# Two top-k rounds moved behind the halo rows' mask, one scaling moved from VectorE to ScalarE, index products over 128 rows, another warm-up

## The edit

Four edits. First, of the five top-k rounds that stood between the halo queries' blocks and the halo mask, three are left there; the two others stand behind the scaling's place and the low part, so that the 32 rounds stay 32. Second, the scaling of `hp` by the reciprocal leaves DVE (L1501) and becomes an activation on ACT, behind the cast of chunk C_V + 1. Third, the second product of the index dots takes all 128 rows of `iq_st` and `ik_lo`; `hdots` does the same with `iqb_st` in both products, so that the tile `iqb_hi`, its zeroing on POOL and its six copies on DVE (L1421) go. Fourth, after the 15 warm-up products come 16 more on a new float32r tile `warm`, which POOL fills ahead of `ones`, and PE and ACT wait for both.

```diff
-            pe.wait_ge(ones_set, 1)
+            pe.wait_ge(ones_set, 2)
             for n in range(WARM_UP):
                 T.matmul(psum("ssq")[:, 0:P], ones[:], ones[:], start=True, stop=True)
+            for n in range(8):
+                T.matmul(psum("ssq")[:, 0:P], warm[:, 0:P], warm[:, 0:P], start=True, stop=True)
+            for n in range(4):
+                T.matmul(psum("ssq")[:, 0:2 * NQ], warm[:, 0:P], warm[:, 0:2 * NQ], start=True, stop=True)
+                T.matmul(psum("ssq")[:, 0:NQ], warm[:, 0:P], warm[:, 0:NQ], start=True, stop=True)
...
-                    last = T.matmul(psum(name)[:, cols], iq_st[r, p, a, 2:NQ], ik_lo[r, cols], start=False, stop=True)
+                    last = T.matmul(psum(name)[:, cols], iq_st[:, p, a, 2:NQ], ik_lo[:, cols], start=False, stop=True)
...
-                        last = T.matmul(psum("hdots")[:, cols], iqb_hi[:], ik_lo[:, cols], start=False, stop=True)
+                        last = T.matmul(psum("hdots")[:, cols], iqb_st[:], ik_lo[:, cols], start=False, stop=True)
...
                 if j == 1:
                     hi_upto(C_V + 1)
+                    act.wait_ge(hrecip_done, 1)
+                    A.activation(hp[0:HQ], hp[0:HQ], ACT.Copy, scale=recips[0:HQ, NH:NH + 1]).then_inc(hprobs_done, 1)
...
+            G.memset(warm[:].bitcast(f32), 1.0).then_inc(ones_set, 1)
             G.memset(ones[:], 1.0).then_inc(ones_set, 1)
...
-            dve.wait_ge(blocks_zero, 2)
-            for a, rows in enumerate((slice(0, HD), slice(HD, P))):
-                for c in range(0, HR, ROW):
-                    V.tensor_copy(iqb_hi[rows, c:c + HQ].rearrange("p (q r a) -> p q r a", q=2, a=2)[:, :, :, a],
-                                  iq_st[rows, :, a, 0:2].rearrange("p r q -> p q r")).then_inc(iq_blocks_done, 1)
...
-            topk_rounds(13, 18)
+            topk_rounds(13, 16)
...
-            topk_rounds(18, 19)
+            topk_rounds(16, 17)
             dve.wait_ge(hexp_done, 1)
             step(hrecip_done, V.reciprocal(recips[0:HQ, NH:NH + 1], sums[0:HQ, NH:NH + 1]))
-            V.tensor_scalar(hp[0:HQ], hp[0:HQ], recips[0:HQ, NH:NH + 1], None, ALU.mult).then_inc(hprobs_done, 1)
-            topk_rounds(19, 20)
+            topk_rounds(17, 19)
...
-            topk_rounds(20, ROUNDS)
+            topk_rounds(19, ROUNDS)
```

More of the change, by code:

```diff
@@ L237, in build @@
     iqb_st = at("iqb_st", [P], f32r, CV + 8 * KB)
-    iqb_hi = at("iqb_hi", [P], f32r, CV + 8 * KB + 512)
     s_bc = at("s_bc", [2, S], f32, CV + 8 * KB)
@@ L289, in build @@
     cv = own("cv", [CT, NQ], f32, mg_at)
+    warm = own("warm", [2 * NQ], f32r, mg_at)
     v7_f = own("v7_f", [ST, HD], f32, mg_at + 4 * CT * NQ)
@@ L620, in index_dots @@
                 name, p, a = ("dots", hh), hh // 2, hh % 2
-                r = slice(HD * a, HD * a + HD)
                 take(name)
@@ L645, in last_dots @@
                     take("hdots")
-                    pe.wait_ge(iq_blocks_done, 9)
+                    pe.wait_ge(iq_blocks_done, 3)
                     for cols in HALVES:
                         T.matmul(psum("hdots")[:, cols], iqb_st[:], ik_hi[:, cols], start=True, stop=False)
-                        last = T.matmul(psum("hdots")[:, cols], iqb_hi[:], ik_lo[:, cols], start=False, stop=True)
+                        last = T.matmul(psum("hdots")[:, cols], iqb_st[:], ik_lo[:, cols], start=False, stop=True)
                     ends(last, "hdots")
@@ L885, in sqrt @@
                 A.activation(dst, src, ACT.Sqrt).then_inc(sqrt_done, 1)
-            act.wait_ge(ones_set, 1)
+            act.wait_ge(ones_set, 2)
             A.activation(small[:, 40:41], ones[:, 0:1], ACT.Sqrt).then_inc(table_ready, 1)
@@ L1175, in _ @@
             wait_output(pool, "ssq")
-            G.memset(iqb_hi[:].bitcast(f32), 0.0).then_inc(blocks_zero, 1)
             G.memset(iqb_st[:].bitcast(f32), 0.0).then_inc(blocks_zero, 1)
@@ L1187, in _ @@
             lo_upto(C_KEY[2])
-            pool.wait_ge(blocks_zero, 2)
+            pool.wait_ge(blocks_zero, 1)
             wait_evacuated(pool, "iq")
```

## What the kernel has to compute

```python
dots = einsum('bqhd,bsd->bqhs', iqb, ikf)              # 8 index heads of 64
score = einsum('bqhs,bqh->bqs', relu(dots), iwb)
score = where(causal, score, -inf)
top_val, top_idx = top_k(score, 256)                   # 256 keys of each query
logits = einsum('bqhd,bqkhd->bqhk', qb, k_sel) * scale
p = softmax(logits)
out = einsum('bqhk,bqkhd->bqhd', p, v_sel)
...
merged = g_a * branch_a + g_c * branch_c               # attention and convolution branch
h = h + merged @ w_o
h = h + (silu(gt) * val) @ w_down                      # gt, val: width-3 causal convolution of rmsnorm(h) @ w_up
```

## Baseline

| | us |
|---|---|
| median of 3 runs | 386.37 |
| lowest and highest of them | 385.68, 422.51 |
| span of the profiled execution (slowest core, core 7) | 385.7 |
| spans of its 8 cores | 379.9 to 385.7 |
| PE busy | 363.6 (94%) |
| DVE busy | 287.3 (74%) |
| ACT busy | 155.1 (40%) |
| POOL busy | 118.2 (31%) |

### One profiled run, no edit

How to read it: one execution, slowest core, us unless ns; L and a number is a source line. 1 busy time by engine, 2 the same in 40 slices (tenths; PEclk the granted TensorE clock), 3 DMA queues, 4 the chain that set the end, 5 groups by cost and what they waited for, 6 DMA issues and landing times.

```text
span 385.7 us, 6269 instructions; the slowest of 8 cores (379.9 to 385.7 us)
## 1 busy us (share of the span) xinstructions
PE 363.6 (94%) x2487; PEld 330.7 (86%) x2487; DVE 287.3 (74%) x519; ACT 155.1 (40%) x235; POOL 118.2 (31%) x96
## 2 busy tenths in 40 slices
PE   5996999999999998599999999999999999999894
PEld 5784897578999997599997889999999999999783
DVE  1689165888999999999944788321876788885984
ACT  3791144764273413320047877123202212218721
POOL 0045005244799962560037000012200020103920
PEclk9799699999999999579999999999999999999999
DMA  6973103803899993103235932589999999668901
GB/s 189 333 264 117 46 7 122 255 3 69 243 354 348 332 321 108 56 0 110 109 109 150 331 107 72 158 275 335 341 322 330 341 344 331 227 240 249 321 11 55
DMA packets 22961, 77.47 MB, mean 201 GB/s; under 512 B 2706, under 2 KB 4370, under 8 KB 22804
## 3 DMA queue, kind: packets, MB, share of 16 engines
q1 hardware_dynamic: 21600, 73.64, 57.9%
q10 hardware_dynamic: 1332, 3.42, 3.3%
HBM read 74.16 MB, written 0.53 MB: 194 GB/s over the span
## 4 chain that ended last, share of the span: by engine, by line
PE 63%; DVE 27%; ACT 4%; DMA 3%; issue 1%; SPq 1%; DVEq 0%
PE pair L517 31%; PE pair L507 7%; PE pair L508 7%; PE pair L509 7%; DVE score L1440 6%; DVE top L1439 5%; DVE w_lo L428 4%; DMA x_in<-xT_dram 3%; DVE rank_out L1460 2%; PE pair L754 2%; PE pair L767 2%; DVE sq L1356 2%; DVE rank_out L1462 1%; PE pair L628 1%; PE pair L745 1%
## 5 line engine op out<-in xcount | busy, mean ns | idle before, releaser
L517 PE MATMUL pair<-hg,w_raw 128*128 128x130 f32 x704 | 79.1, 274 | 0.0
L517 PEld LDWEIGHTS pair<-hg,w_raw 128*128 128x128 f32 x704 | 78.9, 190 | 0.0
L428 POOL TENSOR_TENSOR w_lo<-w_raw,w_hi 128x1024 fp32r<-128x1024 f32 x14 | 37.6, 2692 | 104.0 <-ACT w_hi L881 104.0
L517 PE MATMUL pair<-xo,w_raw 128*128 128x130 f32 (+1 forms) x576 | 66.4, 276 | 0.0
L517 PEld LDWEIGHTS pair<-xo,w_raw 128*128 128x128 f32 x576 | 65.3, 191 | 0.6 <-issue 0.5
L1439 DVE MAX8 top<-score 128x8 f32<-128x1024 f32 x32 | 39.2, 1225 | 0.9
L1440 DVE MATCH_REPLACE8 score<-top,score 128x1024 f32<-128x1024 f32 x32 | 38.7, 1209 | 0.0
L507 PE MATMUL pair<-xg,w_hi 128*128 128x512 f32 x80 | 33.9, 423 | 3.9 <-DVE xg L1351 3.9
L428 DVE TENSOR_TENSOR w_lo<-w_raw,w_hi 128x1024 fp32r<-128x1024 f32 (+1 forms) x18 | 30.3, 1724 | 7.7 <-ACT w_hi L881 7.7
L881 ACT CAST w_hi<-w_raw 128x1024 fp32r<-128x1024 f32 (+1 forms) x32 | 31.6, 1020 | 7.2 <-DMA w_raw<-wts_dram 7.2
L508 PE MATMUL pair<-xg,w_hi 128*128 128x512 f32 x80 | 32.9, 412 | 0.0
(11 more groups left out here) (241 smaller groups left out, 645.5 us busy)
## 6 DMA issues: line engine op xcount, KB each, us to landing
w_raw<-wts_dram SPq DMA_DIRECT2D x128, 512.0 KB, 8.6
x_in<-xT_dram SPq DMA_DIRECT2D x8, 512.0 KB, 12.9
k_st<-k_lo ACTq DMA_DIRECT2D x8, 256.0 KB, 7.5
s_bc<-hs_dram ACTq DMA_DIRECT2D x1, 1024.0 KB, 7.8
x_res<-xT_dram SPq DMA_DIRECT2D x8, 65.0 KB, 3.6
cbias<-cbias_dram SPq DMA_DIRECT2D x1, 512.0 KB, 18.4
gfin<-gfin_dram SPq DMA_DIRECT2D x1, 512.0 KB, 8.8
out_dram<-result SPq DMA_DIRECT2D x2, 256.0 KB, 2.1
```

The lines of the kernel that those rows point to most:

```text
L428: who.tensor_tensor(w_lo[s][:, b], w_raw[s][:, b], w_hi[s][:, b].bitcast(f32), ALU.subtract).then_inc(w_lo_done[lo_engine(c)], 1)
L517: last = T.matmul(out, w_raw[s][:, first_block + k], x[:, k, cols], start=k == 0, stop=k == blocks - 1)
```

## A guess before measuring

PE was taken to hold 63% of the chain and DVE 27%, with waits between them. The span sum 385.7 - 13.2 + 0.9 = 373.4 us gave a median of 374.1 us, range 371.5 to 378.5.

## Measured

Run time went down by 2.7%.

The changed kernel takes 375.75 us (median of 4 executions, 374.64 to 376.63) against 386.09 us for the kernel before (median of 4 with the ones shown above; three of them took 385.68 to 386.37, one 422.51). The ratio is 0.9726, 95% interval 0.9705 to 0.9748: faster by 2.7%. Predicted were 374.1 us in a range of 371.5 to 378.5. Some executions (27 of 58 of the kernels with the longer warm-up, 2 of 82 of those with the warm-up of before) had two or more cores 6 to 47 us later than the others, at a granted clock of 0.92 or less, and are left out of every ratio and mean, and of every median but the 386.09.

What follows compares the result with a forecast made beforehand.

Steps and rivals of the forecast that it cites:

- Index dots, -3.2: Eight index-dot heads: with 128 rows throughout, each takes 0.91 instead of 1.33 us, saving 3.2 us.
- Rival A: Index dots: the rows of a product don't matter, so 3.2 us stay: 377.3 us; chance 0.06.
- Waits, -4.8: Halo part: PE's waits for the maximum and the scaled hp shrink from 5.43 to 0.65 us, saving 4.8.
- co 3, -2.0: Halo part: co 3 runs at the full clock, 1.84 instead of 3.83 us, giving back 2.0 us.
- Rival E: Halo part: change does nothing, the wait moving on to hpt in full; chance 0.06 together with an unlucky slowest core.
- rival C: ACT's scaling of hp comes late behind the cast of C_V + 1; 3 us late: about 380 us; chance 0.08.
- The values' clock, -2.8: Value products: 16 that ran at the low clock save 0.17 us each, 2.8 us.
- Rival D: Clock falls at a gap ahead of the values and stays low through them, up to 407 us; chance 0.02.
- DVE at s 0, slack 1.45 with PE last: At s 0: DVE's slack shrinks from 8.65 to 1.45 us, and PE still comes last.
- rival B: DVE becomes the last at s 0 or at the maximum; three us less make 375.7 us; chance 0.12.
- Warm-up, +0.9: Kernel start: 16 added products make the first products run at full clock, gaining nothing and costing 0.9 us.
- From span to median, +0.7: Whole kernel: the runs' median, 386.37 us, lies 0.7 us above the slowest core's 385.7 us span; added at the end.

Runs made afterwards that it cites:

- the first run with added products: Kernel before with 28 unread products at the end of co 2 and 12 ahead of hpt: 386.2 us, ratio 0.999.

## Afterwards

### Why the prediction came out, and where it did not

**Index dots, -3.2.** The mechanism is shown: 1.33 to 0.94 us a head, the rows alone worth 3 us at the end. The step that failed is "PE is busy without a gap from there to 152.7, so its hscore, q, gates, hl and co come 3.2 us earlier". From iw to co 0 core 7 gained 2.3: hs came 3.0 us earlier, and 0.63 were then lost to a weight chunk for which core 7 did not wait before. I had not looked at the loads in between. It did no harm at hpt, since DVE, not PE, set that. Rival A falls.

**Waits, -4.8, co 3, -2.0, hpt, -0.4.** Measured -7.5 together for -7.2. L1496 came at 145.90 (forecast 145.5), the reciprocal at 150.86 (150.7), ACT's scaling took 1.15 us, hpt started at 152.34 (152.0). But the terms are not separate, as I had them: the first run with added products gave co 3 its full clock back and hpt did not move. So "That gives co 3 back 2.0 us" failed as a gain of its own. On all cores hpt follows L1496, by 8.06 us before and 6.44 after. The number held because I had taken hpt's own time, 152.0, from DVE's chain. The right sum is: L1496 7.8 us earlier behind iw (3.0 through hs and 5.2 through two rounds, less 0.3), and 1.6 by the scaling on ACT. It comes to nearly the same number as mine. Rival E falls, and so does rival C: ACT had done the cast of C_V + 1 before the reciprocal was there, and the scaling waited 0.19 us for it. A late load does show itself at a place next to the one that C named: the cast of C_V, not C_V + 1, holds ACT's copy of `hmask`.

**The values' clock, -2.8.** Measured -2.8 on core 7 and -2.1 in the mean of the cores (41.4 to 39.3), and shown by itself (39.0 us on all cores with the idle filled and DVE's chain as before). I had gone by idles of 3.7 and 3.9 us; 1.98 us stood ahead of the low clock on four cores of six. Rival D falls: no core with up to 1.65 us of idle ahead of hpt had a low clock in the values.

**DVE at s 0, slack 1.45 with PE last.** This step failed, and it is one of the signs by which the prediction called itself wrong (DVE's wait at s 0 nil). DVE was last by 0.4 us on core 7 (PE's logits would have been there at 191.92 + 1.43 = 193.35, DVE began at 193.73). From L1496 to the mask it took 47.8 us where 43.6 + 5.2 - 2.8 = 46.0 were forecast. The sum left out that the mask's two instructions now run beside POOL's work on the values, which came 12.8 us earlier (198.99 to 186.22) and the mask only 3.8: L1508 took 1.60 us instead of 0.69, L1509 2.06 instead of 1.23, which is 1.7 of the 1.8. In all profiled cores the two took 0.69 and 1.22 to 1.23 us where POOL was idle. So rival B's condition, DVE's shift over 1.45 us too small, came true on five of eight cores, and its price did not, since PE has gates behind s 0: from s 0 to the end it is 180.8 us in the mean of the cores before and after. The run with the later mask says how much later the mask would have to be, 3 to 4 us. It is chance that the 375.75 measured is B's 375.7, and 0.25 outside the forecast's own 373 to 375.5: B's path did not give it.

**Warm-up, +0.9.** This term was too large; alone the edit is 0.9996 (0.9978 to 1.0015), and taken out it changes 375.75 to 375.73. The 16 products took 2 us (6.65 to 8.7), not 3 to 6. What I had read from core 5 is true of single cores (idle of 4.09 us, sums of 3.6 us), but the slowest core of an execution mostly paid it before as well.

**From span to median, +0.7.** This step compared two different things. In every execution counted the device time is 1.75 to 2.17 us above the slowest core's span, mostly 1.8. So the profiled execution of before took about 387.5 us (estimated from that), 0.6 to 1.4 above the medians of the kernel before (386.09 to 386.91), and the one of after 374.9, 0.8 below. Between the two profiles lie 12.6 us, which the forecast's 12.3 meets; between the medians 10.3, and in the mean span of a core 11.1. All of the 1.65 us by which 374.1 missed is of this kind (1.1 at the kernel before, 0.8 at the one after, less 0.3 that the forecast fell short of the gain): the sum was made on an execution, and on a core, that was later than most, and held against the median of four others. That the terms themselves met to 0.4 us is partly luck: the warm-up and the dots were each about 1 us off, with opposite signs.

### What to carry to other kernels

When PE waits on a chain of another engine, count from the instruction that releases it (here hpt, 6.44 or 8.06 us behind L1496 on every core) rather than adding up waits and slow products, and count the low clock only for work that nobody else bounds. An idle of PE of 1.7 to 2.6 us stood ahead of a half-speed stretch on 13 of 20 cores here (they are in the last section), so moving other engines' work out from ahead of such a wait pays twice. Where eight cores scatter by more than a term of the sum, take the mean over the cores of the profile and not its slowest, and place the profiled execution by its own device time.

### What the runs showed that I had not expected

The idle that stands ahead of a low clock is short, and idles of the same length did not always have the same outcome. Over the profiled cores of before, after and eleven of the runs (102 cores), the idle ahead of hpt was at most 1.65 us on 58, and on each of these the values ran at the full clock; of the 44 with 1.69 us or more, 37 had the low one. Of these 44, 24 are cores of the kernel before, of the dots alone and of the warm-up alone, most of which had an idle ahead of co 3 too (up to 4.1 us), so that the two can't be told apart there. On the other 20 the clock was low behind the idle ahead of hpt on 13, and full on 7, one of them with 2.28 us. And at s 0 in the run with the later mask, idles of 0.52 and 0.95 us within 3 us stood ahead of a granted clock of 0.50 to 0.56 for some 6 us on core 3, while 0.99 and 0.96 us on core 4 did not.

At the full clock the values took 39.0 us on 37 of those 58 cores and 39.8 on 21. In the kernel after these are cores 1, 5 and 6: all 192 products stand there, 0.207 us apart instead of 0.203, at a granted clock of 1.00 as on the others. They are the three cores on which DVE waited at s 0. The cores thus differ by more than loads and granted clock, and no run here says by what.

The products of 64 and 128 rows in turn take 0.33 us each, of 128 rows throughout 0.23: half the rows in every second pair cost more than all of them, since the loads no longer run ahead. The same turn still stands in the head logits of the kernel after (L746 with 128 rows, L748 with 64): four products took 1.31 us on core 7 (193.14 to 194.45). No run changed that.
